# Gathering the first two tiles of the values stage inside the experts stage before it

## The diff under test

GpSimd issues the four gathers of tiles 0 and 1 at the end of its stream in the experts stage of layer 0, after a signal (`passed_end`) that ScalarE gives when the last store to `s_ys` has landed. ScalarE waits for that store and gives the signal after four of the eight pieces of the second half of the values weights; before, it did so after all eight. The buffer `y` gets its place before the experts stage's buffers and shares room with some of them, and the two semaphores of the gathers live over the clearing between the layers. In the values stage GpSimd begins with tile 2. In layer 1, where no values stage follows, the wait and the signal stay where they were.

```diff
--- before.py
+++ after.py
@@ -850,6 +850,11 @@
          "silu", "hidden", "hidden_transposed", "hidden_high", "hidden_low", "w2_product", "rows", "stored"))
     passed_end, w2_high_end, w2_low_end, y_end, ys_end = (S(f"{tag}_{n}") for n in (
         "passed_end", "w2_high_end", "w2_low_end", "w2_product_end", "rows_end"))
+    if R.next is not None:
+        early = Ctx(nc, "ly_")
+        early.sb("below", [P, 2 * 2 * DK * VH + 2 * DK * NTOK + 2 * DK * P - R.size])
+        R.next.y = early.sb("y", [P, 2, 2, D])
+        early.close()
     c = Ctx(nc, tag + "_")
     HK = DE // P
     raw, raw_ready = R.raw, R.raw_ready
@@ -931,6 +936,13 @@
                     gather(b, idx[:, 0:1])
                     pool.wait_ge(gathered, b * 16 + 16)
                     pool.sem_inc(xg_ok, 1)
+            if R.next is not None:
+                pool.wait_ge(passed_end, 1)
+                for t in range(2):
+                    for k in range(2):
+                        pool.indirect_dma_start(out=R.next.y[:, t, k, :], out_offset=None, in_=A["s_ys"][:, :],
+                                                in_offset=bass.IndirectOffsetOnAxis(ap=R.slot[:, k, t:t + 1], axis=0),
+                                                bounds_check=MBLK * P - 1).then_inc(R.next.got[t], 16)
 
         @block.tensor
         def _(pe):
@@ -1085,6 +1097,8 @@
 
             if R.next is None:
                 last_rows()
+                act.wait_ge(stored, last * 16 + 48 + ONE)
+                act.sem_inc(passed_end, 1)
             else:
                 def next_high(half):
                     act.wait_ge(R.next.ready[half], 16)
@@ -1093,14 +1107,15 @@
                     for k in range(DK):
                         if half == 0 and k == 4:
                             rows_before(last)
+                        if half == 1 and k == 4:
+                            act.wait_ge(stored, last * 16 + 48 + ONE)
+                            act.sem_inc(passed_end, 1)
                         act.activation(R.next.high[:, half, k], raw[half][:, k], ACT.Copy, scale=G.gcol[:, GAIN_KV, k:k + 1])\
                             .then_inc(R.next.high_ok, 1)
 
                 next_high(0)
                 last_rows()
                 next_high(1)
-            act.wait_ge(stored, last * 16 + 48 + ONE)
-            act.sem_inc(passed_end, 1)
 
         @block.vector
         def _(dve):
@@ -1274,6 +1289,7 @@
     R.next = None
     if layer == 0:
         R.next = Ctx(nc, "wv_")
+        R.next.got = G.lasting
         R.next.ready, R.next.high_ok, R.next.low_ok = ([G.sem(f"wv_ready{n}") for n in range(2)], G.sem("wv_high"), G.sem("wv_low"))
     stage_route(nc, G, A, f"r{layer}", layer, R, F)
     if layer == 0:
@@ -1350,7 +1366,7 @@
 
 
     S = G.sem
-    got = [S(f"va_gathered{u}") for u in range(2)]
+    got = R.next.got
     stored = [S(f"va_stored{u}") for u in range(2)]
     (first, done, sq, var_ok, root_ok, rstd_ok, rows_ok, tr_ok, high_ok, low_ok, kept, prod, out_ok, warm) = (
         S("va_" + n) for n in ("first", "added", "squares", "var", "root", "rstd", "rows", "transposed", "high", "low", "kept",
@@ -1407,7 +1423,7 @@
 
         @block.gpsimd
         def _(pool):
-            for t in range(TILES):
+            for t in range(2, TILES):
                 after(pool, tr_ok, t - 1)
                 after(pool, sq, t - 1)
                 n = rows_of(t)
@@ -2205,9 +2221,10 @@
     room = Ctx(nc, "lr_")
     room.sb("room", [P, 2 * DK * NTOK])
     raw = room.sb("wr", [P, 2, DK, P])
-    turn = Ctx(nc, "ly_")
-    y = turn.sb("y", [P, 2, 2, D])
+    turn = Ctx(nc, "lt_")
+    turn.sb("y_room", [P, 2, 2, D])
     turn.close()
+    y = R.next.y
     ring = WeightRing(G, raw, room)
     H.h_ready = [G.sem(f"h_ready{n}") for n in range(2)]
     H.low_ok = ring.low_ok
@@ -2266,6 +2283,7 @@
     G.lg = G.sb("logits", [P, TILES, ROUTE])
     G.bias = G.sb("bias", [P, ROUTE])
     G.st = G.sb("stats", [P, 3, TILES])
+    G.lasting = [nc.alloc_semaphore(f"va_gathered{u}") for u in range(2)]
     R = [router(nc, G, layer) for layer in range(2)]
     F = layer_conv(nc, G, A, R[0])
     layer_moe(nc, G, A, 0, R[0], F)
@@ -2275,6 +2293,7 @@
     stage_combine_out(nc, G, A, "c1", R[1])
     for r in reversed(R):
         r.close()
+    sems.extend(G.lasting)
     clear_sems()
     G.close()
```

## What the kernel has to compute

```python
xs = t_pad[slot_tok].reshape(n_blocks, EXPERT_BLOCK, d)
def expert_block(args):
    xb, e = args
    return (jax.nn.silu(xb @ w1[e]) * (xb @ w3[e])) @ w2[e]
ys = lax.map(expert_block, (xs, block_expert)).reshape(n_slots, d)
ys = ys * slot_gate[:, None].astype(ys.dtype)
moe = jnp.zeros((n_tok + 1, d), t.dtype).at[slot_tok].add(ys)[:n_tok]
h = h + moe
...
k, v = jnp.split(rmsnorm(h, g) @ w_kv, 2, axis=-1)
```

## Baseline

| quantity | value |
|---|---|
| median of 3 runs | 2383.04 us (2382.55 to 2384.77) |
| profiled execution | 2383.66 us, its span 2381.7 us |
| TensorE busy | 2230.7 us, 94% of the span |
| VectorE busy | 1271.1 us, 53% |
| ScalarE busy | 996.3 us, 42% |
| GpSimd busy | 301.4 us, 13% |

### One profiled run, no edit

The page is one execution under the profiler, slowest core; times in us unless marked ns, Lnnn a source line. Parts: engine busy times, 40 slices in busy tenths (PEclk is TensorE's granted clock), DMA queues, the critical chain, the costliest instruction groups (busy, mean ns, idle before and its releaser), DMA issues. The chain is left out here.

```text
span 2381.7 us, 35809 instructions
## 1 busy us (share of the span) xinstructions
PE 2230.7 (94%) x12388; PEld 1971.5 (83%) x12389; DVE 1271.1 (53%) x2049; ACT 996.3 (42%) x1589; POOL 301.4 (13%) x222
## 2 busy tenths in 40 slices
PE   7999999699999997999999999998996999999991
PEld 7999988678888886879999999996786788888880
DVE  4434442556547655427545555453665545567455
ACT  5111122345547654212443444445453445566442
POOL 0000000001111101113222222113000000110003
PEclk9999999799999998999999999999997999999995
DMA  5011121447769975542333334426524575788676
GB/s 188 27 54 54 45 105 45 177 185 293 289 228 378 379 264 143 202 129 96 125 86 113 120 111 127 126 77 228 202 79 172 200 271 200 290 302 305 252 229 251
DMA packets 212379, 425.57 MB, mean 179 GB/s; under 512 B 34864, under 2 KB 87856, under 8 KB 208944
## 3 DMA queue, kind: packets, MB, share of 16 engines
q1 hardware_dynamic: 191360, 349.90, 42.1%
q0 software_dynamic: 12416, 45.09, 5.5%
q10 hardware_dynamic: 8496, 29.13, 3.0%
HBM read 349.10 MB, written 85.48 MB: 182 GB/s over the span
## 5 line engine op out<-in xcount | busy, mean ns | idle before, releaser
L1115 DVE TENSOR_TENSOR raw_low_w<-raw_w,raw_high_w 128x2048 fp32r<-128x2048 f32 x128 | 287.2, 2285 | 24.3 <-ACT raw_high_w L1020 24.2
L1723 PE MATMUL hd_pj<-lb_xh,lr_wh 128*128 128x384 f32 (+1 forms) x768 | 270.7, 352 | 3.5 <-PEq L1381 3.5
L1723 PE MATMUL hd_pj<-lb_xh,lr_wl 128*128 128x384 f32 (+1 forms) x768 | 252.6, 329 | 0.0
L1723 PE MATMUL hd_pj<-lb_xl,lr_wh 128*128 128x384 f32 (+1 forms) x768 | 252.5, 329 | 0.0
L1020 ACT ACTIVATE raw_high_w<-raw_w 128x2048 fp32r<-128x2048 f32 x120 | 223.1, 1911 | 25.7 <-DMA raw_w<-in_expert_w 25.7
L1115 DVE TENSOR_TENSOR e_wl_w<-raw_w,e_wh_w 128x2048 fp32r<-128x2048 f32 x62 | 139.3, 2288 | 157.6 <-ACT e_wh_w L1020 157.6
L229 PE MATMUL cv_pp<-lx_xh,lx_wh 128*128 128x384 f32 (+1 forms) x576 | 189.4, 329 | 3.0 <-DVE lx_wl L420 3.0
L229 PE MATMUL cv_pp<-lx_xh,lx_wl 128*128 128x384 f32 (+1 forms) x576 | 188.5, 327 | 0.0
L229 PE MATMUL cv_pp<-lx_xl,lx_wh 128*128 128x384 f32 (+1 forms) x576 | 188.5, 327 | 0.0
L943 PE MATMUL e_pa<-raw_high_w,e_xh 128*128 128x512 f32 x424 | 167.1, 394 | 12.1 <-DVE e_xl L1125 8.4
L943 PE MATMUL e_pb<-raw_high_w,e_xh 128*128 128x512 f32 x424 | 170.3, 402 | 0.0
(11 more groups left out here) (290 smaller groups left out, 4671.3 us busy)
## 6 DMA issues: line engine op xcount, KB each, us to landing
raw_w<-in_expert_w SPq DMA_DIRECT2D x96, 2048.0 KB, 11.8
s_ys<-e_ys ACTq DMA_DIRECT2D x50, 512.0 KB, 6.3
s_ys<-e_zero SPq DMA_DIRECT2D x32, 512.0 KB
lr_wr<-in_w_heads SPq DMA_DIRECT2D x32, 512.0 KB, 5.5
mg_og<-s_og SPq DMA_DIRECT2D x24, 520.0 KB, 4.5
h<-in_conv_w_in_t SPq DMA_DIRECT2D x7, 1536.0 KB, 6.5
s_og<-hd_ob SPq DMA_DIRECT2D x16, 520.0 KB, 6.0
hd_vb<-out_o_v SPq DMA_DIRECT2D x16, 512.0 KB, 7.1
```

The lines of the kernel that those rows point to most:

```text
L1115: op = dve.tensor_tensor(wl[m][:, k, :], raw[m][:, k, :], wh[m][:, k, :].bitcast(F32), ALU.subtract)
L1723: mm = pe.matmul(pj[x % 2][:, 0:cn], w[:, q % 2, k, :], v[:, k, c0:c0 + cn], start=(k == 0 and m == 0), stop=(k == DK - 1 and m == 2))
```

## Measured

The edit hardly moved the run time (+0.25%).

| | before | after |
|---|---|---|
| median of 13 runs | 2383.27 us (2378.06 to 2387.05) | 2388.40 us (2385.82 to 2395.46) |
| ratio, 95% interval | | 1.0025, 1.0018 to 1.0032 |
| profiled execution | 2383.66 us, span 2381.7 us | 2395.46 us, span 2393.4 us |

The change costs about 5 us. The profiled execution of after is the longest of its 13 runs, so its span says little; the seam, the stretch between the two stages, is compared from the end of the last expert product on, in each trace. That end lies 0.55 us earlier in the trace of after, so times of the two traces are not to be subtracted as they stand.

The account below looks back on a forecast made before the run. Bound: a chain of VectorE's weight pieces, TensorE's restart and idle transposes, and the gather wait before VectorE's first add. Gather wait swapped for idle transposes, sum 0; held clock worth 1.0 to 1.4 us; predicted 2382.8 us, range 2380.8 to 2385.2.

Parts of the forecast that it names:

- The step that failed: End of the experts stage: it waits only for GpSimd's gather issue, until about 933.2; TensorE restarts near 934.8 instead of 933.54.
- the strongest case against it: GpSimd's stream ends only when gathers land, some 6 us after issue; TensorE restarts near 940, about 2388 us; slower chance 0.08.
- The first add may start some 6 us earlier: VectorE's first add, at 940.88 after a 7.24 us wait for the gathers, may start some 6 us earlier.
- The wait for data has turned into a wait for the idle transposes: Ahead of tile 0's transposes: idle transposes still take 11.34 us, ending near 946.2, so the start is unchanged, sum 0.
- Without TensorE's idle gap ahead of tile 0's transposes the clock may hold: First value products: without the idle 1.33 us ahead, the clock may not fall to 0.50, worth 1.0 to 1.4 us.
- the mis-sized term: TensorE's restart at the stage border: forecast near 934.8 instead of 933.54, after GpSimd's issue until about 933.2.

## Review

### Why the prediction was wrong

It forecast no change (2382.8 us, 2380.8 to 2385.2); the kernel became 5 us slower, 2388.4 us against 2383.27. **The main cause: GpSimd's stream, on which the end of the experts stage waits, ends only when the gathers that it issued have landed, and not when it has issued them.** The stage's end moved from where VectorE ended (7.3 us behind the last expert product, at 931.9 us in the trace before) to where the drain that closes GpSimd's stream ended (15.3 us behind it, at 939.3 us after), and TensorE stood idle for 16.7 us instead of 9.0. With the gathers alone put back the idle time was 9.0 us again and the time 2382.55 us against 2384.15 us of before on the same chip.

Point by point:

- **The step that failed: the stage's end would wait only until GpSimd has issued its four gathers, near 933.2, so that TensorE restarts near 934.8.** The issue itself was as forecast: it ended 8.8 us behind the last expert product (at 932.9), where the forecast comes to 8.6. But the drain that closes GpSimd's stream ran on to 939.3, 6.5 us longer, and the restart came at 940.7, 16.7 us behind the last expert product where the forecast comes to 10.2.
- **The drain follows the landing.** It ended 1.2 us behind the last landing with four full gathers, with two, and with four of a quarter of the rows, while its distance from the end of the issue was 6.5, 5.7 and 3.2 us.
- **The trace of before held this.** The last stage of that kernel also ends GpSimd's stream with gathers. There the end of the stream (L1191) and the last gather read:

```profile
L1191 POOLq DRAIN  x1: 24971/24971/24971, 2342.0 to 2342.0; - x1
```

```profile
L1196 POOL DMA_INDIRECT c_y<-s_ys,moe_slot x1: 956/956/956, 2356.3 to 2356.3; - x1
...
DMA to landing us min/median/max: 9.9/9.9/9.9
```

  The last gather was issued by 2357.3 and landed at 2366.2; the drain ended at 2367.0. There it cost nothing, because GpSimd was off the path: VectorE worked until 2376.9. The prediction named a stream that ends only with the landing, and 2388 us by it, as the strongest case against it, but gave a slowdown of over 0.2% a chance of only 0.08, without looking at how such a stream ends. The mechanism of that case was right; that its time came within 0.4 us of the measured one is in part luck, since it put the restart 6.5 us later than before (it was 7.7), and what it left out, a gain of 1.2 us in all, made up for that. The Trainium skill, page "Perfetto Trace Analysis", section "DMA Instruction — SWDGE (GPSIMD)", says that the recorded end of such an instruction is the end of descriptor generation and not of the data's movement. This trace agrees: the row of the last early gather ends at 932.9, and its data landed at 938.1.
- **"The first add may start some 6 us earlier": it did not.** It started 16.8 us behind the last expert product, against 16.3 before. The add belongs to the next stage, and that stage started only when all the gathers, tile 1's among them, were in: tile 0's two had landed by 934.7, the add started at 940.8.
- **"The wait for data has turned into a wait for the idle transposes": right.** The normalized rows were ready at 946.0 and TensorE was busy with idle transposes until 951.4. With forty of them instead of eighty the time was 2383.63 us, a ratio of 0.9999 to before.
- **Without TensorE's idle gap ahead of tile 0's transposes the clock may hold, worth 1.0 to 1.4 us: it held, and the gain was 1.4.** In the first value products the granted clock read 1.00 instead of 0.50, and the stretch from them to tile 1's transposes took 5.8 us instead of 7.2. In the two traces with the gap (before, and with the gathers put back) the clock read 0.50 there, in the four without it 1.00; a run that changes the gap alone was not made. Some of it was lost again behind it.

The sum with the mis-sized term put right: 7.73 us at the restart, less 1.96 ahead of tile 0's transposes and 1.46 up to tile 1's, nearly all of it from the clock, and 0.93 lost later, is 5.24 us against 5.13 measured.

### What to carry to other kernels

A gather that GpSimd issues ahead of a stage's border is not in flight across it if GpSimd's stream is drained there: the border then waits for the landing, and every engine with it. (Other engines' transfers were not tried.) Before work is moved to the end of an engine's stream, look in the trace for how that stream ends (a drain is the sequencer's and does not count as busy) and compare its end with the landing, not with the last row of work. And where idle work keeps an engine busy until data comes, earlier data is worth nothing until that idle work is shortened with it.

### What the runs showed of the hardware that was not expected

In every trace here, a drain on GpSimd lasted until the gathers that it issued had landed: 0.8 us beyond the last landing at the end of the kernel before, and 1.2 us beyond it at the border between the layers, whether four gathers of 128 rows were in flight, two, or four of 32 rows. With none in flight, in the kernel before, it took 2.1 us and ended long before the border. The row of a drain began before gathers ahead of it in the stream had started (at 929.1, where the last started at 931.9), so only its end is to be read. With 32 rows instead of 128 the last of the four gathers landed 2.9 us after its start instead of 6.2, while its own row stayed at about 1 us (914 and 999 ns). Whether the border could be passed without the drain was not tried.
